# Levels of a triangular inverse and their matrix L on 64x64 instead of 32x32 array tiles

**Trace summary.** One profiled execution on the slowest core, in us unless ns is written; L12 is line 12 of the kernel. 1 busy time (PEld: TensorE's weight loads), 2 busy tenths in 40 slices (PEclk: granted clock), 3 DMA queues, 4 the chain that ended last, 5 costly groups with the idle time before them and its releaser, 6 DMA issues.

```text
span 1413.5 us, 68628 instructions; the slowest of 8 cores (1378.1 to 1413.5 us)
## 1 busy us (share of the span) xinstructions
PE 1265.4 (90%) x30884; PEld 1128.0 (80%) x30884; DVE 874.9 (62%) x1983; ACT 716.1 (51%) x1685; POOL 610.9 (43%) x872
## 2 busy tenths in 40 slices
PE   5999988988989898898999999889999989888887
PEld 4988877888888788888888888888888888866543
DVE  5899665666567667665656656756655575566422
ACT  4333365555556555555565557565555554443311
POOL 2444364534445544553545454536353642423001
PEclk8999998989899999999999999989898999988777
DMA  6343301010101010101010110111120110321001
GB/s 209 122 157 89 120 32 62 6 61 4 63 3 62 5 62 4 63 5 61 8 60 23 43 34 34 33 33 33 34 63 33 34 41 26 122 78 33 2 16 45
DMA packets 18707, 71.36 MB, mean 50 GB/s; under 512 B 2032, under 2 KB 2160, under 8 KB 16368
## 3 DMA queue, kind: packets, MB, share of 16 engines
q1 hardware_dynamic: 18416, 66.97, 14.1%
HBM read 61.72 MB, written 5.24 MB: 47 GB/s over the span
## 4 chain that ended last, share of the span: by engine, by line
PE 80%; DVE 9%; issue 8%; ACT 2%; DMA 1%; POOL 0%; DVEq 0%; SPq 0%; ACTq 0%
PE b_acc L1683 33%; PE b_banks L1806 6%; PE b_banks L1823 6%; PE b_banks L1790 6%; PE b_banks L1874 3%; PE b_banks L548 3%; PE b_banks L2003 2%; PE b_banks L1929 2%; PE b_banks L1943 2%; PE b_acc L1720 2%; PE b_acc L1732 2%; PE b_banks L1836 2%; DVE b_conv L489 1%; PE b_banks L1973 1%; PE b_banks L1849 1%
## 5 line engine op out<-in xcount | busy, mean ns | idle before, releaser
L1683 PE MATMUL b_acc<-b_x_hi,b_w_hi 128*128 128x256 f32 x1152 | 350.3, 305 | 3.9 <-issue 2.7
L1683 PE MATMUL b_acc<-b_x_hi,b_w_lo 128*128 128x256 f32 x1152 | 351.2, 305 | 2.5 <-issue 2.4
L1683 PE MATMUL b_acc<-b_x_lo,b_w_hi 128*128 128x256 f32 x1152 | 350.1, 306 | 2.4 <-issue 2.4
L1683 PEld LDWEIGHTS b_acc<-b_x_hi,b_w_hi 128*128 128x128 f32 x1152 | 239.2, 208 | 8.7 <-issue 2.8
L1683 PEld LDWEIGHTS b_acc<-b_x_hi,b_w_lo 128*128 128x128 f32 x1152 | 238.1, 207 | 9.3 <-issue 4.4
L1683 PEld LDWEIGHTS b_acc<-b_x_lo,b_w_hi 128*128 128x128 f32 x1152 | 237.9, 207 | 8.7 <-issue 3.9
L1141 POOL COPY b_carry<-b_raw 128x1 f32<-128x1 f32 x144 | 35.3, 245 | 237.9 <-ACT b_raw L923 237.2
L922 ACT ACTIVATE b_mix<-b_raw,b_mu 128x256 f32<-128x256 f32 x144 | 72.8, 505 | 121.9 <-DVE b_raw L1361 121.0
L1227 POOL TENSOR_TENSOR b_S<-b_S_sum,b_W_end 128x256 f32<-128x256 f32 x63 | 40.3, 640 | 183.1 <-DVE b_X_V L1515 108.7
L1806 PEld LDWEIGHTS b_banks<-b_U,b_L_T 32*32 32x32 f32 x8192 | 83.9, 110 | 33.4 <-issue 18.3
L979 ACT ACTIVATE b_Y<-b_banks 128x256 f32<-128x256 f32 x64 | 24.6, 384 | 167.6 <-PE b_banks L1790 167.6
(11 more groups left out here) (223 smaller groups left out, 3075.8 us busy)
## 6 DMA issues: line engine op xcount, KB each, us to landing
b_xT<-in_xT_seen SPq DMA_DIRECT2D x16, 1024.0 KB, 5.1
b_xT<-in_x_seen SPq DMA_DIRECT2D x15, 1024.0 KB, 5.1
a_w<-in_w_units SPq DMA_DIRECT2D x20, 512.0 KB, 4.7
b_mix<-in_w_prefix SPq DMA_DIRECT2D x8, 576.0 KB, 4.3
a_xT<-in_xT_own SPq DMA_DIRECT2D x4, 544.0 KB, 7.4
own_mix<-a_mix SPq DMA_DIRECT2D x8, 256.0 KB, 2.6
b_ow_conv<-in_w_out SPq DMA_DIRECT2D x2, 1024.0 KB, 5.7
b_ow_gated<-in_w_out SPq DMA_DIRECT2D x2, 1024.0 KB, 6.4
```

Source lines behind the costliest of these rows:

```text
L1683: last = pe.matmul(pj[g % 2], w[:, o, kb], x[:, m % 2, kb], start=kb == 0 and n == first_term, stop=kb == KB - 1 and n == last_term)
```

**Timings so far.**

| | before |
|---|---|
| time, median of 3 runs | 1405.96 us (1395.89 to 1406.42) |
| the profiled execution's own time | 1415.29 us |
| span of its slowest core | 1413.5 us (cores 1378.1 to 1413.5) |
| PE busy, instructions | 1265.4 us (90%), 30884 |
| DVE busy | 874.9 us (62%) |
| ACT busy | 716.1 us (51%) |
| POOL busy | 610.9 us (43%) |
| mean granted TensorE clock, slowest core | 0.904 |

**Computes.**

```python
def wkv7_scan(r, w, k, v, kk, a):
    def step(state, inp):
        r_t, w_t, k_t, v_t, kk_t, a_t = inp
        sa = jnp.einsum('bhvk,bhk->bhv', state, -kk_t)
        state = (state * w_t[:, :, None, :]
                 + sa[..., None] * (kk_t * a_t)[:, :, None, :]
                 + v_t[..., None] * k_t[:, :, None, :])
        y = jnp.einsum('bhvk,bhk->bhv', state, r_t)
        return state, y
    ...

def reference(x, ...):
    h = rmsnorm(x, pre_g[l])
    p = h @ w_in[l]                      # 1024 -> 2176 shifted + 1536 channels
    ps = token_shift(p[..., :N_SHIFT], mu_shift[l])
    ...
    o = wkv7_scan(rh, split_heads(decay), kh, vh, kk, split_heads(a))
    o = group_norm_heads(o, ...) + bonus
    y_rwkv = o * jax.nn.silu(z_r)
    c = layer_norm(causal_depthwise_conv(u * jax.nn.sigmoid(gt), dw_w[l], dw_b[l]), ...)
    y_conv = jax.nn.silu(c) * jax.nn.silu(z_c)
    out = jnp.concatenate([y_rwkv, y_conv], axis=-1) @ w_out[l]
    return x + rmsnorm(out, post_g[l])
```

**Patch.** The level masks, L, U, its transpose and Q become 64 wide for each chunk and head instead of 32, and the levels' products run on two 64x64 tiles of the array instead of four 32x32 ones. L is formed by one product for each chunk and head, masked by one operation, and its lower left block is no longer kept in a tile of its own; the separate copy of the inverse (IT), the mask product on GpSimd (LM) and ScalarE's two diagonal copies go. The transposes of B and K move ahead of the third levels, from between the two off-diagonal products, and a fill stands there instead; FILL_SHARES becomes even. The two x products of the older tile come ahead of the levels' u products. The input's split and low part move later in the slot, and the diagonal tile diag takes the place of log_W.

```diff
--- before.py
+++ after.py
@@ -51,14 +51,11 @@
     sc, tc = s % CH, np.arange(CH)[None, :]
-    sb, tb = s % QB, np.arange(QB)[None, :]
     parts = {
 ...
         "ident": s == t,
-        "eye": sb == tb,
-        "pair": (tb % 2 == 1) & (sb == tb - 1),
-        "sooner": sb < tb,
-        "sides": s // QB % 2 == np.arange(2)[None, :],
+        "eye": sc == tc,
+        "pair": (tc % 2 == 1) & (sc == tc - 1),
         "before": sc < tc,
@@ -67,8 +64,8 @@
-        level = (sb // b % 2 == 1) & (tb // b == sb // b - 1)
-        parts[f"level{b}"] = level[:, np.arange(QB) // b % 2 == 0]
+        level = (sc // b % 2 == 1) & (tc // b == sc // b - 1)
+        parts[f"level{b}"] = level[:, np.arange(CH) // b % 2 == 0]
     place, at = {}, 0
@@ -583,7 +580,7 @@
-FILL_SHARES = (17, 17, 17, 17, 17, 0, 17, 18)
+FILL_SHARES = (15, 15, 15, 15, 15, 15, 15, 15)
 FILLS = len(FILL_SHARES)
@@ -614,11 +611,11 @@
     steps = [("lora_w", e), ("lora_a", e), ("L", i), ("ak0", i), ("ak1", i),
-             ("q2", i), ("q8", c), ("y1", p), ("u2", i), ("u8", c), ("x10", p), ("x11", p),
+             ("q2", i), ("q8", c), ("y1", p), ("x10", p), ("x11", p), ("u2", i), ("u8", c),
              ("q4", i), ("q16", c), ("kk", e), ("s1", p and s - 2 < tiles - 1), ("o1", own_p),
-             ("ar0", own_i), ("ar1", own_i), ("yT", own_y),
+             ("bkT0", i), ("bkT1", i), ("ar0", own_i), ("ar1", own_i), ("yT", own_y),
              ("u4", i), ("u16", c), ("y0", c), ("mean", s == CONV + 1), ("var", s == CONV + 7),
-             ("q32", c), ("bkT0", i), ("bkT1", i), ("vT", i), ("d32", c), ("bonus", own_i),
+             ("q32", c), ("d32", c), ("vT", i), ("bonus", own_i),
              ("x00", c), ("x01", c), ("s0", c), ("rs", s % 2 and 0 <= (s + 3) // 2 < tiles // 2), ("o0", own_c)]
@@ -648,7 +645,7 @@
     x_loaded, n_loaded = first.x_loaded, first.n_loaded
-    xhi, ss, diag, rsb = first.xhi, first.ss, first.diag, first.rsb
+    xhi, ss, rsb = first.xhi, first.ss, first.rsb
     xlo = kept_at("x_lo", [P, 2, KB, RB], F32R)
@@ -665,6 +662,7 @@
     cum = sb("log_W", [P, NP, TT])
+    diag = cum[:, 0:2]
     W = sb("W", [P, NP, 2, CH + 1])
@@ -675,19 +673,16 @@
     WE = sb("W_end", [P, 3, NP, 2])
-    LM = sb("L_mask", [P, NH, QB])
-    LD = sb("L_T", [P, 2, NH, QB])
-    LO = sb("L_T_off", [P, 2, NH, QB])
-    U = sb("U", [P, 2, NH, QB])
-    U0T = sb("U_T_first", [P, NH, QB])
-    UT = sb("U_T", [P, 2, NH, QB])
-    IT = sb("inverse_T", [P, 2, NH, CH])
-    Q = sb("Q", [P, 2, NH, QB // 2])
+    LT = sb("L_T", [P, 2, NH, CH])
+    U = sb("U", [P, 2, NH, CH])
+    U0T = sb("U_T_first", [P, NH, CH])
+    UT = sb("U_T", [P, 2, NH, CH])
+    Q = sb("Q", [P, 2, NH, QB])
     AS = sb("A_Ak", [P, 2, 2, NH, CH])
 ...
-    Y = sb("Y", [P, NP, HD])
+    Y = later("Y", [P, NP, HD], "diag")
     R = later("R", [P, 2, NP, 2, 2, CH], "conv")
@@ -1032,7 +1023,7 @@
             hook(1)
-            if s == first_slot + 2 or s % 2 == 0 and 2 <= m < blocks:
+            if s == first_slot + 2:
                 split_x()
@@ -1049,6 +1040,10 @@
                 copy_out(1, s)
+            if has_i:
+                for ck in range(2):
+                    ring.wait_filled(act, (f"bkT{ck}", s))
+                    ring.drained(act.activation(FB[:, i % 2, ck], ring.pairs((f"bkT{ck}", s)), ACT.Copy), (f"bkT{ck}", s))
             if has_e:
@@ -1058,6 +1053,8 @@
                 last.then_inc(rhs_ready, 1)
+            if s % 2 == 0 and 2 <= m < blocks:
+                split_x()
             if ("rs", s) in ring.at and s > first_slot + 1:
@@ -1071,20 +1068,11 @@
                 take_y(0)
-                act.wait_ge(turned_high, 2 * (c + 1))
-                if c >= 2:
-                    ring.wait_filled(act, ("x11", s - 1))
-                act.activation(IT[:, c % 2, :, 0:QB], UT[:, c % 2], ACT.Copy, scale=cst("sides")[:, 0:1])
-                act.activation(IT[:, c % 2, :, QB:], UT[:, c % 2], ACT.Copy, scale=cst("sides")[:, 1:2]).then_inc(diag_ready, 1)
             if has_c:
 ...
                 for par in range(2):
-                    last = act.activation(LO[quad(par, 1), c % 2], ring.blocks(("q32", s), QB)[quad(par, 1)], ACT.Copy)
+                    last = act.activation(LT[quad(par, 1), c % 2, :, 0:QB], ring.blocks(("q32", s), QB)[quad(par, 1)], ACT.Copy)
                 ring.drained(last, ("q32", s))
-            if has_i:
-                for ck in range(2):
-                    ring.wait_filled(act, (f"bkT{ck}", s))
-                    ring.drained(act.activation(FB[:, i % 2, ck], ring.pairs((f"bkT{ck}", s)), ACT.Copy), (f"bkT{ck}", s))
             hook(4)
@@ -1228,18 +1216,12 @@
                 keep_state(1)
+            hook(3)
+            if has_e:
+                form_BK()
+            hook(4)
             if s % 2 == 0 and 2 <= m < blocks:
                 low(m)
-            hook(3)
-            if has_e:
-                pool.wait_ge(rhs_ready, e + 1)
-                if e >= 1:
-                    pool.wait_ge(L_ready, e)
-                pool.tensor_tensor(LM[:], over(cst("sooner"), NH), bc(rhs[:, e % 2].rearrange("p c a -> p (c a)"), QB),
-                                   MUL).then_inc(LM_ready, 1)
-            hook(4)
-            if has_e:
-                form_BK()
             if s == first_own - 2:
@@ -1518,14 +1500,14 @@
                     ring.wait_filled(v, (f"q{b}", s))
-                    ring.drained(v.tensor_tensor(Q[:, s - n], ring.blocks((f"q{b}", s), QB // 2), over(cst(f"level{b}"), NH), MUL),
+                    ring.drained(v.tensor_tensor(Q[:, s - n], ring.blocks((f"q{b}", s), QB), over(cst(f"level{b}"), NH), MUL),
                                  (f"q{b}", s))
 ...
                     cols = even_cols(U[:, n % 2], b)
-                    x = ring.blocks((f"u{b}", s), QB // 2).rearrange("p h (n t) -> p h n t", t=b)
+                    x = ring.blocks((f"u{b}", s), QB).rearrange("p h (n t) -> p h n t", t=b)
                     ring.drained(v.tensor_tensor(cols, cols, x, ADD), (f"u{b}", s))
@@ -1533,17 +1515,15 @@
                     if b == LEVELS[0] and n >= 2:
-                        ring.wait_filled(v, ("d32", s - 1))
-                        v.wait_ge(diag_ready, n - 1)
+                        ring.wait_filled(v, ("x11", s))
                     v.transpose(UT[:, n % 2], U[:, n % 2]).then_inc(turned_low if b in LEVELS[:2] else turned_high, 1)
 ...
                     ring.wait_filled(v, ("d32", s))
-                    v.wait_ge(diag_ready, c + 1)
                     for par in range(2):
                         rows = quad(par, 0)
-                        last = v.tensor_copy(IT[rows, c % 2, :, QB:], ring.blocks(("d32", s), QB)[rows])
+                        last = v.tensor_copy(UT[rows, c % 2, :, QB:], ring.blocks(("d32", s), QB)[rows])
                     ring.drained(last, ("d32", s))
@@ -1561,21 +1541,17 @@
-                v.wait_ge(LM_ready, i + 1)
+                v.wait_ge(rhs_ready, i + 1)
                 if i >= 2:
-                    ring.wait_filled(v, ("q32", s - 1))
+                    ring.wait_filled(v, ("d32", s - 1))
                 ring.wait_filled(v, ("L", s))
-                l = LD[:, i % 2]
-                ch.link(v.tensor_tensor(l, halves(("L", s))[:, 0], LM[:], MUL))
+                l = LT[:, i % 2]
+                ring.drained(v.tensor_tensor(l, ring.blocks(("L", s), CH), bc(rhs[:, i % 2].rearrange("p c a -> p (c a)"), CH), MUL),
+                             ("L", s))
+                ring.wait_drained(v, ("L", s))
                 ch.link(v.tensor_tensor(odd_cols(U0T[:], 1), odd_cols(l, 1), odd_cols(over(cst("pair"), NH), 1), MUL))
 ...
                 v.transpose(U[:, i % 2], U0T[:]).then_inc(turned_low, 1)
-                for par in range(2):
-                    rows = quad(par, 0)
-                    last = v.tensor_tensor(LO[rows, i % 2], halves(("L", s))[rows, 1],
-                                           bc(rhs[rows, i % 2].rearrange("p c a -> p (c a)"), QB), MUL)
-                ring.drained(last, ("L", s))
-                ring.wait_drained(v, ("L", s))
                 v.sem_inc(L_ready, 1)
@@ -1799,11 +1775,10 @@
                 ring.before_fill(pe, (f"q{b}", s))
-                out, cols = ring.blocks((f"q{b}", s), QB // 2), even_cols(U[:, n % 2], b)
+                out, cols = ring.blocks((f"q{b}", s), QB), even_cols(U[:, n % 2], b)
                 for j in range(NH):
-                    for k in range(P // QB):
-                        rows = slice(k * QB, (k + 1) * QB)
-                        last = pe.matmul(out[rows, j], LD[rows, n % 2, j], cols[rows, j], start=True, stop=True)
+                    for par in range(2):
+                        last = pe.matmul(out[half(par), j], LT[half(par), n % 2, j], cols[half(par), j], start=True, stop=True)
                 ring.filled(last, (f"q{b}", s))
@@ -1816,11 +1791,10 @@
                 ring.before_fill(pe, (f"u{b}", s))
```

(50 more changed lines are left out.)

**Effect.** Change in run time: +1.2%.

| | before | after |
|---|---|---|
| time, median of 4 | 1402.93 us | 1418.18 us |
| ratio of the times, 95% interval | | 1.0115 (1.0071 to 1.016) |
| span of the slowest core | 1413.5 us | 1416.7 us |
| PE busy, instructions | 1265.4 us, 30884 | 1292.5 us, 21668 |
| DVE busy | 874.9 us | 972.5 us |

The change made the kernel 1.1% slower; 1520 us, 8% slower, was forecast. The profiled execution of before (1415.29 us) counts as slow and the ratios use fast ones alone, but its core 0 (1381.0 us at a granted clock of 0.924) lies among those of the fast executions (1363.9 to 1397.0 us, 0.918 to 0.946).

What follows compares the result with a forecast made beforehand. TensorE was taken to bound the kernel. Levels +134 to 182 us, VectorE +10 and issue -34 gave net 110 to 160 us; taking somewhat less than the middle, 1520 us, range 1420 to 1575.

Steps and rivals of the forecast that it cites:

- TensorE bounds the kernel: Where the change acts, TensorE is most of the chain that ended last, and another 8% of it is issue.
- the number of columns moved hardly matters to these products: Level products on two 64x64 tiles: the width of the weights sets the cost, 39 to 45 ns each.
- The level term: Level products on TensorE: 256 at 39 to 45 ns a tile of tokens instead of 5.8 us, 134 to 182 us more.
- The rival of 22 ns a product: A 64x64 level product moving 32 columns costs 22 ns; levels stay at 5.6 us, kernel near 1385 us; faster given 0.12.
- issue time shrinks in proportion to the instructions: TensorE loses 9216 of 30884 instructions, 30%, so 34 of 113 us of issue come back.
- VectorE's wider work would be nearly covered: VectorE's masks, sums and transposes become twice as wide, with about 10 us exposed.
- the moved projections cover most of VectorE's work: The moved projections on TensorE hide most of VectorE's twice as wide work, leaving about 10 us exposed.

**Why the kernel became slower by 1%, and not by 8%.**

The change has two parts that work against each other. With the order of before put back (all of it but the place of the two x products) and the 64x64 tiles kept, the kernel took 1380.86 us, 0.988 of before (0.982 to 0.994), while the whole change took 1418.18 us, 1.0115 of before (1.007 to 1.016). So the tiles with their wide data gained about 17 us, and the moves of the order cost about 33 us (0.0235 of 1403) on top. That is the main cause of the measured slowdown: the order, not the dearer tiles. On 32x32 tiles and narrow data all the moves together cost 4.9%.

The forecast of 1520 us was 102 us too high, and for another reason: it sized the level products too high, the stalls that vanish too low, and left the clock out.

Point by point:

- That TensorE bounds the kernel was right, and so was the reading that the number of columns moved hardly matters to these products, the width of the weights does. A 64x64 product that moves 32 columns costs 31.1 ns (64 in 1.99 us), one with 128 rows and 64 columns of weights that moves two costs 31 ns (16 in 0.49 us, from start to the next start), a 32x32 product in a pair of levels 10.0 ns (128 in 1.28 us). The Trainium skill, page "TensorE: Matmul & The Clock Gate", section "LDWEIGHTS (loading the stationary operand)", has the loading time grow with the columns of the weights and not with the rows. The trace agrees in direction: 128 and 64 rows cost the same 31 ns, and by tile of the array (two at a time instead of four) doubling the columns, and here the rows too, took 40 to 62 ns.
- The level term was mis-sized, and this is the largest step that failed. 39 to 45 ns a product and 134 to 182 us in all were forecast; it is 31.1 ns, 8.0 instead of 5.1 us a tile of tokens, 93 us over 32 tiles, and TensorE's busy time in the levels rose by 89.5 us on core 0 (189.6 to 279.1). The fault was in the reading: the duration of a merged row holds the way of its last product through the array, about 0.2 us, and that was shared out over 16 products. From start to the next start the row of products that move two columns gives 31 ns. The rival of 22 ns a product was too low.
- That issue time shrinks in proportion to the instructions, 34 us, was wrong. Of the 65.6 us of stalls on core 0 before, those ahead of the x products left out, none is left, with 30% fewer matmul instructions. With only the level products put back on 32x32 tiles, 85.1 us of stalls returned and the kernel took 1450.45 us, 32 us more than with 64x64. With only half of them put back, 21.0 us returned (one execution), and with the unchanged instructions of before merely spaced by projections the stalls fell from 65.6 to 38.7 us. So it is the pace at which instructions are used up in a stretch that counts: 256 instructions (128 products and their loads) took 1.28 us before and take 4.0 us after. It isn't all: every move of the order on 32x32 tiles raised the stalls to 90.4 us at the same number, and why is open.
- What the stalls are can be read off their place. Counted through the trace, 58 of 60 before, and all 64 with the level products on 32x32 tiles again, begin at the same place in a block of 256 TensorE instructions. The Trainium skill, page "Runtime: NRT & Kernel Launch", section "Instruction fetch mechanics", has instructions fetched in blocks of 16 KiB, 256 instructions each, and the cost mostly hidden. The block agrees with the place of the stalls and with the queue's packets (4.00 MB in 244 packets); that the cost is hidden holds here at 31 ns a product, and not at 10 ns, where 60.3 of the 65.6 us of stalls on core 0 stand at that place.
- The clock was left out of the sum, and it is a large term. Granted clocks were 0.904 to 0.935 before and 0.944 to 0.961 after; on core 0 (0.924 and 0.961), if all of the loss is at half clock, that is 2 x 0.076 x 1381 = 210 us against 2 x 0.039 x 1394 = 109 us at half clock, so by estimate at most 50 us of time given back. It is less where small products run: 128 of them took 1.83 us at a granted clock of 0.50 (1080.25 to 1082.08 us on the slowest core) and 1.28 us at full, not twice as long. The trace shows the clock fall about 2 us after a stall of 0.9 us, which makes such a stall cost more than its own length, but also after a wait for VectorE. Over the kernels the clock follows the stalls only roughly: with at most 46.1 us of them on any core it was 0.944 to 0.976, with 57.8 us and more 0.885 to 0.936, and within that second group more stalls did not mean a lower clock.
- That VectorE's wider work would be nearly covered, 10 us exposed, was too low. The wide mask, two pair operations and transpose ahead of the first q product took 3.1 us in a row on the slowest core (0.70, 0.63, 0.99 and 0.72 us, 715.94 to 719.05), where the narrow ones took 1.6 us (0.42, 0.29, 0.29 and 0.45 us), and the fill before them, cut to 15 of 120 shares, doesn't cover it. On core 0 the waits there rose from 5.8 to 37.1 us, those ahead of the x products from 19.9 to 34.1 us; as 10.0 of those 19.9 us were stalls at that same place in the instruction stream, waiting for VectorE rose there from 9.9 to 34.1 us at most.
- That the moved projections cover most of VectorE's work had the sign wrong for the moves taken together. With the order of before those two waits are 29.8 and 25.2 us instead of 37.1 and 34.1, 16 us less where core 0 is 18 us shorter (1375.9 against 1394.1). Over the eight cores all of TensorE's waits were 14 us less on average (101.9 against 116.0) and the spans 33 us; the granted clock, 0.969 instead of 0.953, is worth up to 24 us of that by the estimate above. Which of the moves does it, the shares, the transposes or the copies on ScalarE, was not tried apart. With 32x32 tiles and narrow data all of TensorE's waits on core 0 rose from 131.9 to 172.6 us by the moves, the stalls among them from 65.6 to 90.4.

The sum on core 0, in rough terms that overlap a little: levels +90, VectorE ahead of the first level +31 and ahead of the x products +14, stalls -66, clock -50 make +19; its span rose by 13 us (1381.0 to 1394.1). In the forecast's terms: levels +134 to +182, VectorE +10, issue -34, clock nothing.

**What to carry to other kernels.**

Where TensorE runs long groups of tiny products, count not only their array time but how fast they use up the instruction stream: idle gaps in the middle of a group of identical products, put down to issue and a multiple of 256 instructions apart, are the sign, and fewer, wider products can win though each costs three times as much. Take a group's cost from its start to the start of the next, not from its merged duration over its count, above all with 16 products. When a change bundles tiles with a new order, run the corners: here the better half (1380.86 us) was hidden under the worse.

**What the runs showed of the hardware.**

- In dense stretches of small products stalls came at 10 ns a product and not at 31: 65.6 us to none on core 0 with 30% fewer matmul instructions, and 21.0 us with half of the level products on 32x32 tiles (one execution). They begin at one place in a block of 256 TensorE instructions of about 64 bytes each: 58 of 60 before, 64 of 64 with the level products on 32x32 tiles again.
- After a 0.90 us stall TensorE's projections slowed from 0.12 to 0.21 us apart, about 2 us later; a fall also followed a wait for VectorE, and none followed another of 1.67 us. Over whole kernels the granted clock ran from 0.885 (issue 9% of the chain) to 0.976 (issue 4%). At half clock 128 products of 32x32 took 1.83 us instead of 1.28.
- A product with 128x64 weights and 2 moved columns and one with 64x64 weights and 32 cost the same 31 ns.
- Each change from projections to small products or back cost about 0.1 us: the next start came 0.21 to 0.23 us after the last, where projections start 0.12 us apart.
